# Splitting the first norm of a two-layer decoder kernel into a halo part and a tile part

## The edit

Layer 0's first norm becomes two norms with numbers of their own, 0 for the halo and 1 for the tile; the numbers of all later norms go up by one. The halo's 256 columns come in four transfers with semaphores of their own, then the other 256 columns in four more. Each norm has its own PSUM bank (2 and 5) and its own buffer for the result of the rsqrt. The tile's norm takes in 4 columns of the halo's half (columns 252 to 512). The next tile's input is issued once 12 squares are done, which now is the fourth square of the second norm. Layer 1's first norm computes what it did.

```diff
@@ -43,8 +43,6 @@
 Q0 = (0, 18)
 FOUT = ((436, 436, 436, 436, 434), (410, 410, 410, 410, 408))
 FSTART = (-130, 0)
-WN0 = (512, 386)
-WPRE = (256, 130)
 DBANK = ((6, 7, 5, 6, 7, 5, 6, 7), (6, 7, 0, 6, 7, 0, 6, 7))
 WBANK = (6, 0, 7, 1, 6, 0, 7, 1)
 
@@ -87,11 +85,12 @@
 
 
 def n_mix(l, tau):
-    return 11 * l + tau
+
+    return 11 * l + tau + 1
 
 
 def n_ffn(l, t):
-    return 11 * l + 6 + t
+    return 11 * l + 7 + t
 
 
 class Mem:
@@ -258,6 +257,7 @@
         self.d_out = [sem("d_wout%d" % k) for k in range(8)]
         self.d_up = [sem("d_wup%d" % k) for k in range(NJ)]
         self.d_dn = [sem("d_wdn%d" % k) for k in range(8)]
+        self.d_xh = [sem("d_xh_%d" % k) for k in range(4)]
         self.d_x0 = [sem("d_x0_%d" % k) for k in range(4)]
         self.d_xn = [[sem("d_xn%d_%d" % (k, h)) for h in range(2)] for k in range(2)]
         self.d_xr = [sem("d_xr%d" % c) for c in range(8)]
@@ -332,9 +332,11 @@
 
     def norm(self, n):
 
-        l, k = n // 11, n % 11
+        if n == 0:
+            return self.xA0[:, :, 0:256], self.sq0, self.rs0, 256, 0
+        l, k = divmod(n - 1, 11)
         if k == 0:
-            return (self.xA0, self.sq0, self.rs0, WN0[0], 0) if l == 0 else (self.xB0, self.fsq, self.rs, WN0[1], 0)
+            return (self.xA0[:, :, 252:512], self.sq0, self.rs, 260, 0) if l == 0 else (self.xB0, self.fsq, self.rs, 386, 0)
         if k < NMT:
             return ((self.xr, self.xG)[l] if k == 1 else self.xna), self.msq, self.rs, tile_cols(l, k), 0
         f = k - 6
@@ -386,7 +388,7 @@
 
     def ready(l, o):
         if o <= 1:
-            t.wait_ge(m.v_hp, 8 * (l + 1))
+            t.wait_ge(m.v_hp if l else m.v_h, 8)
         else:
             t.wait_ge(m.v_h, 8 * (n_mix(l, tile_of(l, o)) + 1))
 
@@ -604,7 +606,8 @@
     t.wait_ge(m.p_ini, 2)
 
     l = 0
-    norm(n_mix(0, 0), 0, 8, 2)
+    norm(0, 0, 8, 2)
+    norm(n_mix(0, 0), 0, 8, 5)
     kv(0, 0)
     kv(0, 1)
     q(0, 1)
@@ -757,10 +760,9 @@
 
     def squares(n, c0, c1):
         x, sq, rs, w, g = m.norm(n)
-        l, k = n // 11, n % 11
         for c in range(c0, c1):
-            if k == 0:
-                a.wait_ge(m.d_x0[c // 2], 16 * (l + 1))
+            if n in (0, 1, 12):
+                a.wait_ge(m.d_x0[c // 2] if n else m.d_xh[c // 2], 32 if n == 12 else 16)
             else:
                 a.wait_ge(m.d_xn[n % 2][c // 3 if c < 3 else 1], loads(n))
             if 8 * n + c >= 4:
@@ -769,7 +771,7 @@
 
     def loads(n):
 
-        return 16 * sum(1 for q in range(n + 1) if q % 11 and q % 2 == n % 2)
+        return 16 * sum(1 for q in range(2, n + 1) if q != 12 and q % 2 == n % 2)
 
     def rsqrt(n, b):
         x, sq, rs, w, g = m.norm(n)
@@ -900,13 +902,15 @@
         a.dma_start(out=m.brep[:, l], in_=m.brep_d[l]).then_inc(m.d_cs, 16)
     a.wait_ge(m.v_ini, 1)
     l = 0
-    squares(n_mix(l, 0), 0, 6)
+    squares(0, 0, 8)
+    rsqrt(0, 2)
+    squares(n_mix(0, 0), 0, 4)
     a.wait_ge(m.v_ini, 12)
     a.activation(out=m.sinT[:], in_=m.trig[:, 2, :].rearrange("p (a b) -> p a b", a=NBLK), func=AF.Sin).then_inc(m.a_ini, 1)
     a.wait_ge(m.v_ini, 13)
     a.activation(out=m.cosT[:], in_=m.trig[:, 3, :].rearrange("p (a b) -> p a b", a=NBLK), func=AF.Sin).then_inc(m.a_ini, 1)
-    squares(n_mix(l, 0), 6, 8)
-    rsqrt(n_mix(l, 0), 2)
+    squares(n_mix(0, 0), 4, 8)
+    rsqrt(n_mix(0, 0), 5)
     a.wait_ge(m.d_cs, 16 * 6)
     for k in range(2):
         a.activation(out=m.esink[:, k, :], in_=m.esink[:, k, :], func=AF.Exp).then_inc(m.a_ini, 1)
@@ -1081,22 +1085,28 @@
     v.wait_ge(m.v_ini, 11)
     v.tensor_scalar(out=r2, in0=r2, scalar1=PI_SAFE, scalar2=-PI_SAFE, op0=ALU.min, op1=ALU.max).then_inc(m.v_ini, 1)
 
-    def norm0(l):
-
-        x, sq, rs, w, g = m.norm(n_mix(l, 0))
-        v.wait_ge(m.a_rs, 2 * n_mix(l, 0) + 2)
+    def halo0():
+        x, sq, rs, w, g = m.norm(0)
+        v.wait_ge(m.a_rs, 2)
         v.wait_ge(m.d_cv, 16)
-        wp, w0 = WPRE[l], tile_cols(l, 0)
         for c in range(8):
-            v.scalar_tensor_tensor(out=m.hM[1][:, c, 256 - wp:256], in0=x[:, c, 0:wp], scalar=m.vecs[:, l, c:c + 1], in1=rs[:, 0:wp],
+            v.scalar_tensor_tensor(out=m.hM[1][:, c, 0:256], in0=x[:, c, 0:256], scalar=m.vecs[:, 0, c:c + 1], in1=rs[:, 0:256],
+                                   op0=ALU.mult, op1=ALU.mult).then_inc(m.v_h, 1)
+
+    def norm0():
+
+        x, sq, rs, w, g = m.norm(n_mix(1, 0))
+        v.wait_ge(m.a_rs, 2 * n_mix(1, 0) + 2)
+        for c in range(8):
+            v.scalar_tensor_tensor(out=m.hM[1][:, c, 126:256], in0=x[:, c, 0:130], scalar=m.vecs[:, 1, c:c + 1], in1=rs[:, 0:130],
                                    op0=ALU.mult, op1=ALU.mult).then_inc(m.v_hp, 1)
         for c in range(8):
-            v.scalar_tensor_tensor(out=m.hM[0][:, c, 0:w0], in0=x[:, c, w - w0:w], scalar=m.vecs[:, l, c:c + 1], in1=rs[:, w - w0:w],
+            v.scalar_tensor_tensor(out=m.hM[0][:, c, 0:258], in0=x[:, c, 128:386], scalar=m.vecs[:, 1, c:c + 1], in1=rs[:, 128:386],
                                    op0=ALU.mult, op1=ALU.mult).then_inc(m.v_h, 1)
 
     def norm(n, c0, c1):
         x, sq, rs, w, g = m.norm(n)
-        l, k = n // 11, n % 11
+        l, k = divmod(n - 1, 11)
         h = m.hM[k % 2] if k < NMT else m.hF
         v.wait_ge(m.a_rs, 2 * n + 2)
         for c in range(c0, c1):
@@ -1269,7 +1279,8 @@
         v.tensor_tensor(out=m.wsT[:], in0=m.wsT[:], in1=m.maskc[:].unsqueeze(1).broadcast_to([128, 4, 128]), op=ALU.mult).then_inc(m.v_lay, 1)
 
     l = 0
-    norm0(l)
+    halo0()
+    norm(n_mix(0, 0), 0, 8)
     v.memset(m.Vaug[:], 1.0).then_inc(m.v_lay, 1)
     if l == 0:
         v.wait_ge(m.a_ini, 4)
@@ -1369,7 +1380,7 @@
         if l == 0:
             v.wait_ge(m.v_mu, NJ * NFT)
             v.memset(m.hM[1][:, :, 0:126], 0.0)
-            norm0(1)
+            norm0()
             for c in range(3):
                 down(0, NFT - 1, c)
             v.memset(m.Vaug[:], 1.0).then_inc(m.v_lay, 1)
@@ -1476,8 +1487,7 @@
     for l in range(2):
         p.dma_start(out=m.wpbd[:, l], in_=m.wpbd_d[l]).then_inc(m.d_cp, 16)
     load_u(0)
-    p.wait_ge(m.v_hp, 8)
-    p.wait_ge(m.v_h, 8)
+    p.wait_ge(m.v_h, 16)
     layer_consts(0)
     for c in range(8):
         load_gp(0, c)
@@ -1498,7 +1508,7 @@
         p.wait_ge(m.t_q, Q0[l] + NJOB[l] - 1)
         n = n_ffn(l, 0)
         for half in range(2):
-            p.wait_ge(m.d_xn[n % 2][half], 16 * sum(1 for q in range(n + 1) if q % 11 and q % 2 == n % 2))
+            p.wait_ge(m.d_xn[n % 2][half], 16 * sum(1 for q in range(2, n + 1) if q != 12 and q % 2 == n % 2))
         for j in range(6):
             load_up(l, j)
         for c in range(8):
@@ -1549,11 +1559,9 @@
 def sync_program(nc, m):
     y = nc.sync
 
-    def load_x0(l):
-        x, sq, rs, w, g = m.norm(n_mix(l, 0))
-        t0 = HALO + tile_start(l, 0) + tile_cols(l, 0) - w
+    def load_x0(x, src, t0, w, done):
         for k in range(4):
-            y.dma_start(out=x[:, 2 * k:2 * k + 2, 0:w], in_=m.xin[l][0][2 * k:2 * k + 2, :, t0:t0 + w].rearrange("c p t -> p c t")).then_inc(m.d_x0[k], 16)
+            y.dma_start(out=x[:, 2 * k:2 * k + 2, 0:w], in_=src[2 * k:2 * k + 2, :, HALO + t0:HALO + t0 + w].rearrange("c p t -> p c t")).then_inc(done[k], 16)
 
     def load_xn(n, src, t0, half):
         x, sq, rs, w, g = m.norm(n)
@@ -1577,8 +1585,9 @@
     for l in range(2):
         x0, x1 = m.xin[l]
         if l == 0:
-            load_x0(0)
-            y.wait_ge(m.a_mn, 8)
+            load_x0(m.xA0, x0, -384, 256, m.d_xh)
+            load_x0(m.xA0[:, :, 256:512], x0, -128, 256, m.d_x0)
+            y.wait_ge(m.a_mn, 12)
             for half in range(2):
                 load_xn(n_mix(0, 1), x0, tile_start(0, 1), half)
             y.wait_ge(m.v_h, 8 * (n_mix(l, 1) + 1))
@@ -1623,7 +1632,7 @@
                 y.wait_ge(m.v_h, 8 * (n_ffn(l, f) + 1))
                 for k in range(3):
                     y.wait_ge(m.d_fs[k], 16 * ((15 - k) // 3 + 1))
-                load_x0(1)
+                load_x0(m.xB0, m.x2_d, -130, 386, m.d_x0)
             for c in range(3):
                 load_xf(l, f, c)
             if (l, f) == (0, NFT - 1):
```

## What the kernel has to compute

```python
def rms_norm(x, g):
    xf = x.astype(jnp.float32)
    y = xf * lax.rsqrt(jnp.mean(xf * xf, axis=-1, keepdims=True) + EPS)
    return (y * g.astype(jnp.float32)).astype(x.dtype)

for l in range(DEPTH):                      # DEPTH = 2, D_MODEL = 1024
    h = rms_norm(x, norm1[l])
    z = h @ w_in[l]                         # pool | q | k | v | sgu u, v | gates
    ...                                     # three branches, merged, residual
    h = rms_norm(x, norm2[l])
    ...                                     # up, causal conv, silu * val, down, residual
```

## Baseline

| | |
|---|---|
| time, median of 3 (lowest, highest) | 2052.87 us (2050.48, 2053.02) |
| the profiled execution's own time | 2055.31 us |
| its span on the slowest core | 2054.3 us |
| spans of the 8 cores | 2038.2 to 2054.3 us |
| TensorE matmul busy | 1886.3 us (92%) |
| VectorE busy | 1378.4 us (67%) |
| ScalarE busy | 932.9 us (45%) |
| the chain that ended last, by engine | PE 80%, DVE 9%, issue 5%, ACT 4%, DMA 1% |
| transfers `xA<-xw` on that chain | 1% |

### Its profile

The page is one execution under the profiler, slowest core; times in us unless marked ns, Lnnn a source line. Parts: engine busy times, 40 slices in busy tenths (PEclk is TensorE's granted clock), DMA queues, the critical chain, the costliest instruction groups (busy, mean ns, idle before and its releaser), DMA issues.

```text
span 2054.3 us, 37111 instructions; the slowest of 8 cores (2038.2 to 2054.3 us)
## 1 busy us (share of the span) xinstructions
PE 1886.3 (92%) x11797; PEld 1064.3 (52%) x11797; DVE 1378.4 (67%) x2556; ACT 932.9 (45%) x1569; POOL 174.6 (8%) x166
## 2 busy tenths in 40 slices
PE   3588898998999999999996988989899999999999
PEld 1365455554555555555553654545557555555555
DVE  4466666666577777686874566666666959586775
ACT  3344535444344445453543355354434637364452
POOL 4110100101310000000103101001013000000000
PEclk9699999999999999999998999999999999999999
DMA  9922012020997212111935420220239950303112
GB/s 188 179 38 82 32 63 93 9 74 14 202 192 140 75 40 66 47 59 51 172 93 86 80 83 24 70 72 19 75 79 190 188 133 1 99 16 84 37 31 54
DMA packets 106170, 170.98 MB, mean 83 GB/s; under 512 B 8960, under 2 KB 75776, under 8 KB 105984
## 3 DMA queue, kind: packets, MB, share of 16 engines
q0 software_dynamic: 31856, 63.41, 19.8%
q1 hardware_dynamic: 72832, 104.51, 17.2%
q10 hardware_dynamic: 1296, 0.69, 0.2%
HBM read 197.36 MB, written 34.64 MB: 113 GB/s over the span
## 4 chain that ended last, share of the span: by engine, by line
PE 80%; DVE 9%; issue 5%; ACT 4%; DMA 1%; DVEq 0%; POOL 0%; ACTq 0%; SPq 0%; POOLq 0%
PE ps L585 32%; PE ps L598 15%; PE ps L540 12%; PE ps L571 4%; PE ps L556 4%; PE ps L402 3%; PE ps L413 3%; DVE th L1215 2%; DVE hM L1103 1%; PE ps L526 1%; PE ps L384 1%; PE ps L427 1%; PE ps L450 1%; DMA xA<-xw 1%; ACT ex L829 1%
## 5 line engine op out<-in xcount | busy, mean ns | idle before, releaser
L585 PE MATMUL ps<-hF,Wup 128*128 128x438 bf16 (+3 forms) x3520 | 661.4, 347 | 0.0
L1244 DVE SCALAR_TENSOR_TENSOR acc<-ps,vecs_s,acc 128x436 f32<-128x436 f32 (+3 forms) x880 | 532.0, 650 | 57.1 <-ACT acc L883 54.8
L883 ACT ACTIVATE acc<-ps,vecs_s 128x436 f32<-128x436 f32 (+3 forms) x440 | 308.4, 703 | 462.2 <-PE ps L585 456.7
L585 PEld LDWEIGHTS ps<-hF,Wup 128*128 128x128 bf16 x3520 | 345.4, 98 | 302.1
L540 PE MATMUL ps<-hM,Wgp 128*128 128x384 bf16 (+3 forms) x2304 | 396.2, 316 | 5.4 <-ACT th L873 3.6
L598 PE MATMUL ps<-gT,Wdn 128*128 128x436 bf16 (+3 forms) x1760 | 318.8, 342 | 0.1
L1215 DVE SCALAR_TENSOR_TENSOR th<-th,ps 128x384 f32<-128x384 f32 (+3 forms) x288 | 149.7, 520 | 222.0 <-PE ps L556 185.7
L540 PEld LDWEIGHTS ps<-hM,Wgp 128*128 128x128 bf16 x2304 | 222.2, 99 | 127.2 <-issue 10.1
L873 ACT ACTIVATE th<-ps 128x384 f32<-128x384 f32 (+3 forms) x288 | 133.1, 463 | 253.8 <-PE ps L540 205.3
L598 PEld LDWEIGHTS ps<-gT,Wdn 128*128 128x128 bf16 x1760 | 170.4, 97 | 144.8 <-issue 0.2
L1262 DVE TENSOR_TENSOR xf<-ps,xf 128x436 f32<-128x436 f32 (+3 forms) x80 | 47.6, 596 | 165.7 <-PE ps L598 163.1
(11 more groups left out here) (138 smaller groups left out, 1579.4 us busy)
## 6 DMA issues: line engine op xcount, KB each, us to landing
Wup<-wup POOLq DMA_DIRECT2D x44, 512.0 KB, 29.3
Wgp<-wgp POOLq DMA_DIRECT2D x16, 1024.0 KB, 24.7
x<-xr SPq DMA_DIRECT2D x72, 192.0 KB, 2.1
Wdn<-wdn POOLq DMA_DIRECT2D x16, 704.0 KB, 66.4
xr<-xw SPq DMA_DIRECT2D x40, 192.0 KB, 4.7
xf<-x SPq DMA_DIRECT2D x32, 218.0 KB, 3.2
x<-xf SPq DMA_DIRECT2D x32, 218.0 KB, 2.2
xf<-x SPq DMA_DIRECT2D x32, 205.0 KB, 3.8
```

The costliest lines, as they stand in the source:

```text
L585: i = t.matmul(ps[:, b, 0:w], lhsT=m.Wup[j][:, gv, kc, :], rhs=m.hF[:, kc, 0:w], start=(kc == 0), stop=(kc == 7))
L883: a.activation(out=m.acc[:, v % 3, gv, 0:w], in_=ps[:, (2 * v + gv) % 5, 2:2 + w], func=AF.Identity, scale=m.vecs[:, l, 62 + ch * 3 + 2:62 ...
L1244: v.scalar_tensor_tensor(out=acc, in0=ps[:, (2 * q + gv) % 5, k:k + w], scalar=m.vecs[:, l, 62 + ch * 3 + k:62 + ch * 3 + k + 1], in1=acc, ...
```

## Expected

The start was taken to wait on x's last landing: 13 us later, less 4.2 us saved behind it, a slip of 8 to 9 us, taken as 7.5, giving 2060.4 us, range 2048.0 to 2064.5.

## Measured

Slower: a run takes 0.58% more time than it did.

The changed kernel takes 2062.75 us (median of 5, lowest 2062.36) against 2053.02 us (median of 5) for the kernel before. The ratio is 1.0058, 95% interval 1.0032 to 1.0085: slower by about half a per cent. Disturbed runs are left out of the comparison. The ratio compares means, 2064.98 against 2052.99 us, and one of its four runs of the changed kernel, at 2072.22 us, lifts it: the other three average 2062.56 us, a ratio of 1.0047.

The account below looks back on a forecast made before the run.

Parts of the forecast that it names:

- Kernel slower, and why: At the kernel's start: halved input rows double x's packets, queues share by packets, x lands later; 2060.4 us, slower 0.65.
- The round: Input queues at the start: one packet per queue in turn takes 0.28 us instead of 0.33, a packet of x 0.055.
- The landing: Last input transfer of x: lands near 34 us instead of 21, 13 us later; the halo near 18 us.
- The saving behind the landing: Between last landing and first key/value projection: halo weightings leave the path, last squares, sums and rsqrt halve; about 4.2 us.
- I take 7.5 us, as the round may be shorter than estimated: Slip of the kernel's start: 7.5 us taken instead of the 8 to 9 us summed, giving 2060.4 us.
- The other side: Input at the start: queues share by bytes, x lands at 21 us, 4.2 us kept in full: 2048.7 us; faster 0.22.
- TensorE carries the slip to the end: After the start: weight loads stay ahead of need, so TensorE's chain hands the start's whole slip to the kernel's end.

## Afterwards

### Why the prediction was right in its direction and too small

- **Kernel slower, and why: right, with one part of it missing.** The forecast was that input rows of 256 columns instead of 512 would make twice as many packets, that the queues take turns packet by packet, and that x would therefore land about 13 us later. With the rows halved in the old kernel and its norm left as it was, the time rose by 0.62% (interval 0.41 to 0.84%), as much as with the whole change (0.58%). With the second weight load held back and all rows still halved, the ratio was 1.0001. With the change kept and the rows packed back to 2 KB, the input landed at 25.5 us instead of 34.5. That is the main cause of the outcome: the input lands late, because its halved rows wait about twice as many turns behind the weights' 2 KB packets. From 16 to 20 us the same rows moved at 249 packets beside the weights and at 776 without them.
- **The round: right in size, partly by luck.** A round is one packet from each queue; it was forecast to shrink from 0.33 to 0.28 us because a packet of x would take 0.055 us instead of 0.10. From 11 to 21 us the changed kernel's queue moved 577 packets, 36 for each of the 16 engines, so 0.277 us each. The 0.33 us before had been read from the landings of two transfers; the 434 packets of x counted before make it 0.37. The packet of x took 0.067 us; the packets of the weights were a little shorter too, 0.192 us against 0.201, which the forecast did not count on, and made up for it.
- **The landing: right in size, and in part by luck.** "Near 34 us, 13 us later": as means over the cores the last transfer landed at 34.5 us against 21.5, and on single cores at 32.9 to 35.7. All 13 us were put down to the packets. Their number accounts for 9 of them, by the kernel with packed rows. The other 4 us remain there with eight transfers of full rows in place of four, and the forecast had no term for them; their cause stays open. The halo's input was put near 18 us; its last squares started at 18.6 to 20.2 us.
- **The saving behind the landing, "about 4.2 us": right in mechanism, mis-sized on half of the cores.** It is 4.2 us where ScalarE is free when the last transfer lands: on core 4 block 1, the first full key/value projection, began 8.71 us after the landing (33.85 to 42.56), against 12.95 before. On the slowest core it was 9.75 us (35.7 to 45.45), so 3.2 saved; the mean is 3.9. The term missed that the split puts the logarithm of the halo before the sine: one more table load of 1.28 us, with sine and cosine of 1.3 us together, now stands between the tile's squares. With sine and cosine moved ahead, no table load was left behind the landing, block 1 came 2.7 us earlier (about 1 us of it by an earlier landing) and the ratio was 1.0034, though its interval overlaps that of 1.0058. The Trainium skill, page ScalarE: Activation LUTs, section What ACT_TABLE_LOAD costs, gives 1283 ns for such a load; the trace agrees with 1.28 us.
- **The step that failed is the last one: "I take 7.5 us, as the round may be shorter than estimated".** The sum itself was 8 to 9 us, and the round was not shorter. The start slipped by 9.1 us as a mean over the cores at block 1 (13.0 of landing less 3.9 saved) and by 8.9 at block 2, the start of the next full key/value projection; the medians of the times differ by 9.7 us. The allowance had no row behind it. The mean ratio puts the slowdown at 11.9 us (6.6 to 17.5), but about 2.4 us of that come from one run of 2072.22 us. The slip also differs from core to core, from 7.0 to 11.7 us at block 1, with the landing and with whether the sine stood in the way. The forecast was one slip for all cores, while the time is that of the slowest: in the profiled executions block 1 slipped by 11.7 us on the core that ended last.
- **The other side: did not happen.** Sharing by bytes would have kept the landing at 21 us and given 2048.7 us. The 4.2 us it rested on are real: with sine early and the weights held, block 1 started 3.5 us before that of the old kernel. They were lost again to a 5 us wait for the query weights.
- **TensorE carries the slip to the end: right.** The slip at block 2 is 0.43% of the time, inside the ratio's interval, and the median spans of the two groups of four cores grew by 8.9 and 9.3 us.

### What to carry to other kernels

Halving a transfer's rows along their contiguous dimension doubles its packets at constant bytes; here, beside a busy queue of weights, that and the split into eight transfers moved the landing from 21.5 to 34.5 us. So split along another dimension, or pack the source so that rows keep their length, which brought it back to 25.5 us. Before cutting a phase in two, read from the queues' packet counts whose turn it will have to wait for, and check that a function of another table does not come to stand between the halves. Holding a competitor back only pays until its own consumer waits, as the query projection did for 5 us with its weights held.

### What the runs showed of the hardware

- The queues share the engines by packets, not bytes. With three queues busy, the counts over 10 us were 520, 434 and 516 before and 561, 577 and 575 after, with rows of x of 2 KB and 1 KB. The Trainium skill, page DMA: Bandwidth & Descriptors, section Queues, rings and completion order, says that each engine goes round the queue rows packet by packet, and the trace agrees. It puts about 9 to 17 descriptors into a packet; what the profile counts as a packet held one row of x. Equal counts say that the queues moved equal numbers of rows, and not how many rows a turn takes.
- A packet of x at half the size took 0.242 x 160 us / 577 = 0.067 us against 0.101, so two thirds and not the 0.055 forecast.
- Eight transfers of full rows instead of four, each transfer adding 16 packets to the count, landed 1 to 3 us later where the second weight load was also late (15.08 us), and 4 us later where it was on time (10.15 us, rows packed).
- The slip of the start differed by up to 4.8 us between cores that run the same program.
